# Hybrid attention and conv-GLU block on 8 cores: side products paced by kind, B of the convolution read from its bank by VectorE, the gate tiles' middle tap on ScalarE

**Profile.** How to read it: one execution, slowest core, us unless ns; L and a number is a source line. 1 busy time by engine, 2 the same in 40 slices (tenths; PEclk the granted TensorE clock), 3 DMA queues, 4 the chain that set the end, 5 groups by cost and what they waited for, 6 DMA issues and landing times.

```text
span 2867.1 us, 61866 instructions; the slowest of 8 cores (2836.1 to 2867.1 us)
## 1 busy us (share of the span) xinstructions
PE 2428.7 (85%) x19856; PEld 1353.5 (47%) x19918; DVE 1646.2 (57%) x2736; ACT 1761.3 (61%) x2930; POOL 1021.1 (36%) x971
## 2 busy tenths in 40 slices
PE   6996788867888978887989889888988898899985
PEld 2443444434455544554555445545554554444442
DVE  3552544435773477447744874576467546857573
ACT  3434666666568765775677567656766776426461
POOL 1443101102550155216521651354145314536361
PEclk9998999998999999999999999999999999999997
DMA  7445324453212432243234323432442233366462
GB/s 166 112 105 83 53 48 65 70 97 111 82 58 73 149 115 73 76 152 111 70 100 140 120 75 107 134 102 82 129 140 80 81 123 121 116 236 203 149 209 65
DMA packets 186018, 314.15 MB, mean 110 GB/s; under 512 B 27952, under 2 KB 105264, under 8 KB 184624
## 3 DMA queue, kind: packets, MB, share of 16 engines
q1 hardware_dynamic: 167024, 284.50, 32.6%
q0 software_dynamic: 18688, 25.69, 6.5%
HBM read 289.69 MB, written 65.54 MB: 124 GB/s over the span
## 4 chain that ended last, share of the span: by engine, by line
PE 58%; DVE 19%; issue 10%; ACT 5%; DMA 4%; POOL 3%; DVEq 1%; SPq 0%; ACTq 0%; POOLq 0%
PE PS L918 12%; PE PS L1025 11%; PE PS L1020 9%; PE PS L899 6%; PE PS L981 6%; PE PS L1002 3%; DVE u L1499 3%; ACT pT L1140 2%; DVE g L1499 2%; DVE u L1496 2%; PE PS L867 2%; PE PS L869 2%; DVE g L1496 2%; DVE u L1501 2%; PE PS L863 2%
## 5 line engine op out<-in xcount | busy, mean ns | idle before, releaser
L1140 ACT ACTIVATE pT<-PS,tab 128x512 bf16<-128x512 f32 x1920 | 1184.1, 692 | 602.6 <-PE PS L899 601.3
L1025 PE MATMUL PS<-h,wr 128*128 128x458 bf16 (+1 forms) x3168 | 734.1, 365 | 152.4 <-DVE g L1501 74.7
L918 PE MATMUL PS<-vt,pT 128*128 128x129 bf16 x8192 | 645.9, 225 | 23.9 <-DVE acc L1446 14.9
L918 PEld LDWEIGHTS PS<-vt,pT 128*128 128x128 bf16 x8192 | 526.2, 100 | 220.8 <-issue 131.3
L1025 PEld LDWEIGHTS PS<-h,wr 128*128 128x128 bf16 x3168 | 289.1, 99 | 428.5 <-issue 237.4
L717 POOL TENSOR_TENSOR u<-g,u 128x456 f32<-128x456 f32 (+1 forms) x198 | 238.7, 1206 | 550.6 <-DVE u L1501 531.4
L899 PE MATMUL PS<-qb,kT 64*128 64x256 bf16 x4096 | 337.6, 277 | 76.1 <-ACT pT L1140 57.4
L1020 PE MATMUL PS<-at,wr 128*128 128x456 bf16 (+1 forms) x1584 | 355.4, 367 | 16.0 <-POOL at L732 11.9
L899 PEld LDWEIGHTS PS<-qb,kT 64*128 64x128 bf16 x4096 | 154.3, 95 | 277.2 <-issue 256.3
L732 POOL TENSOR_TENSOR at<-u,sg 128x456 bf16<-128x456 f32 (+1 forms) x198 | 230.5, 1164 | 40.3 <-POOL sg L727 33.5
L981 PE MATMUL PS<-hT,wc 128*128 128x512 bf16 x732 | 188.8, 394 | 54.2 <-ACT bsb L1100 39.7
(11 more groups left out here) (131 smaller groups left out, 2336.2 us busy)
## 6 DMA issues: line engine op xcount, KB each, us to landing
wr<-wup_s SPq DMA_DIRECT2D x396, 256.0 KB, 2.9
wr<-wdn_s SPq DMA_DIRECT2D x144, 224.0 KB, 2.9
wr<-wout_s SPq DMA_DIRECT2D x72, 256.0 KB, 5.1
wr<-wdn_s SPq DMA_DIRECT2D x72, 256.0 KB, 3.4
x_s<-xw SPq DMA_DIRECT2D x8, 1824.0 KB, 7.6
xr<-x_s SPq DMA_DIRECT2D x64, 228.0 KB, 3.5
yT<-res SPq DMA_DIRECT2D x8, 1824.0 KB, 7.4
xt<-xT SPq DMA_DIRECT2D x7, 2048.0 KB, 17.6
```

The costliest lines, as they stand in the source:

```text
L918: ins = e.matmul(obank(m, s), pT[g % NPT][:, m, 256 * u + 128 * s:256 * u + 128 * s + 128], vt[:, ST.kb[g] + u, h, 0:129], start=(ST.first ...
L1025: ins = e.matmul(o[:, 0:n], wt[:, k, :], h2[:, k, 0:n], start=(k == 0), stop=(k == 7))
L1140: e.activation(pT[g % NPT][:, :, 256 * u:256 * u + 256], src[:, :, 256 * u:256 * u + 256], AF.Exp, bias=bias, scale=0.125).then_inc(a_ex, 1)
```

**Old kernel.**

- median time, 3 runs: 2863.22 us (2859.97 to 3137.23)
- the profiled execution: 2869.1 us, its slowest core's span 2867.1 us
- granted clock of the 8 cores: 0.955 to 0.961
- TensorE (PE) busy over the span: 2428.7 us, 85%
- VectorE (DVE): 1646.2 us, 57%
- ScalarE (ACT): 1761.3 us, 61%
- GpSimd (POOL): 1021.1 us, 36%
- convolution beside attention, about 330 to 780 us: TensorE busy 357.7 of 450 us
- channel mixing beside attention, 780 to 2460 us: TensorE busy 1464.1 of 1680 us
- after attention, from about 2460 us: TensorE busy 337.3 of 407 us

**Reference program.**

```python
h = rms_norm(x, g_mix_pre);  u = h @ w_mix_in                      # (4096, 1024) @ (1024, 3072)
b_gate, c_gate, h_in = split(u[..., :1536], 3)
y_conv = group_rms(b_gate * dwconv3(c_gate * h_in, conv_w))        # 8 groups of 64
# differential attention, 4 heads x 2 maps of 64, not causal, bias -slope_h * |t - s|
y_att = 0.8 * rms_norm((softmax1 - lam * softmax2) @ V)
x = x + rms_norm(concat(y_conv, y_att) @ w_mix_out)
h = rms_norm(x, g_ffn_pre)
gate, up = split(dwconv3(h @ w_up, conv_w3, conv_b), 2)            # 2 x 2816 channels
x = x + rms_norm((silu(gate) * up) @ w_down)
```

**Patch.** Three things are edited. `pace` deals 4.5 products a step while a gate or up tile is in turn and 6.5 otherwise, and 5.1 once attention is over; before it was 5.1, and 4.5 in the last chunk of queries and 5.1 after it. In the convolution ScalarE no longer copies B out of its bank: VectorE multiplies the bank itself by `zb` one step earlier, and a column that passes from tile to tile is kept in `bc` instead of GpSimd's carry. For every gate tile ScalarE computes the middle tap and the bias (`act_mid`) at the head of its step, before the exponentials, and VectorE adds the two outer taps; before, this held only for the windows after attention, and behind the exponentials. The copy of `ch` also goes ahead of the exponentials, and the gate work of windows 7 and 8 is one step later on ScalarE and GpSimd.

```diff
-PACE, PACE_LAST = 5.1, 4.5
+PACE_UP, PACE_OTHER, PACE_ALONE = 4.5, 6.5, 5.1
...
     def pace(self):
...
-            credit = min(credit + (PACE_LAST if step // 128 == NCH - 1 else PACE), 8.0)
+            credit = min(credit + (PACE_ALONE if step >= 128 * NCH else PACE_UP if kind in ("g", "u") else PACE_OTHER), 8.0)
...
+                    kind = key[0]
...
         def pool_step(e, step):
...
-                elif kind == "cb" and i < 31:
-                    pool_carry_b(e, i)
...
-            for kind, w, i in BE.on(step - 2):
-                if kind == "u":
-                    pool_t(e, w, i)
-            for kind, w, i in BE.on(step - 5):
-                if kind == "g":
-                    pool_at(e, w, i)
+            for late in range(2):
+                for kind, w, i in BE.on(step - 2 - late):
+                    if kind == "u" and alone(w) == (late == 1):
+                        pool_t(e, w, i)
+            for late in range(2):
+                for kind, w, i in BE.on(step - 5 - late):
+                    if kind == "g" and alone(w) == (late == 1):
+                        pool_at(e, w, i)
...
         def pe_free(e, key):
...
             elif kind == "cb":
-                e.wait_ge(a_b, w + 1)
+                e.wait_ge(v_yb, w + 1)
+                e.wait_ge(v_bc, w + 1)
...
-        def act_conv_b(e, i):
-            key = ("cb", i, 0)
-            e.wait_ge(p_f, BE.count[key])
-            if i >= 2:
-                e.wait_ge(v_yb, i - 1)
-                e.wait_ge(l_cb, i - 1)
-            e.activation(bsb[i % 2][:, 1:513], ps[BE.bank[key]], AF.Copy).then_inc(a_b, 1)
...
         def act_step(e, step):
+            for kind, wi, i in BE.on(step - 1):
+                if kind == "ch":
+                    act_conv_h(e, wi)
+                elif kind == "g":
+                    act_mid(e, (kind, wi, i), g0, a_g)
             if step + 2 < ST.n:
                 act_exp(e, step + 2)
             for key in BE.on(step - 1):
                 kind, wi, i = key
-                if kind == "g" and alone(wi):
-                    act_mid(e, key, g0, a_g)
-                elif kind == "u" and alone(wi):
+                if kind == "u" and alone(wi):
                     act_mid(e, key, u0, a_u)
...
-                elif kind == "ch":
-                    act_conv_h(e, wi)
-                elif kind == "cb":
-                    act_conv_b(e, wi)
...
+            for kind, wi, i in BE.on(step - 5):
+                if kind == "g" and alone(wi):
+                    act_gate1(e, wi, i)
             for kind, wi, i in BE.on(step - 4):
                 if kind == "g" and alone(wi):
-                    act_gate1(e, wi, i)
+                    act_gate(e, wi, i)
             for kind, wi, i in BE.on(step - 3):
-                if kind == "g":
+                if kind == "g" and not alone(wi):
                     act_gate(e, wi, i)
...
         def dve_conv_y(e, i):
+
+            key = ("cb", i, 0)
+            o = ps[BE.bank[key]]
             W = 513 if i % 8 == 7 else 512
+            e.wait_ge(p_f, BE.count[key])
             e.wait_ge(v_z, 3 * i + 3)
-            e.wait_ge(a_b, i + 1)
-            if i > 0:
-                e.wait_ge(l_cb, i)
...
-            e.tensor_tensor(yb[i % 2][:, 0:W], bsb[i % 2][:, 0:W], zb[:, 0:W], op=ALU.mult).then_inc(v_yb, 1)
+            e.tensor_tensor(yb[i % 2][:, 1:W], o[:, 0:W - 1], zb[:, 1:W], op=ALU.mult)
+            if i > 0:
+                e.wait_ge(v_bc, i)
+            e.tensor_tensor(yb[i % 2][:, 0:1], bc[i % 2][:, 0:1], zb[:, 0:1], op=ALU.mult).then_inc(v_yb, 1)
+            if i > 0:
+                e.wait_ge(v_yb, i)
+            if i % 8 == 7:
+                e.memset(bc[(i + 1) % 2][:, 0:1], 0.0).then_inc(v_bc, 1)
+            else:
+                e.tensor_copy(bc[(i + 1) % 2][:, 0:1], o[:, 511:512]).then_inc(v_bc, 1)
...
         def dve_taps(e, key, t, col, c, mid):
...
-            if alone(w):
+            if kind == "g":
+                e.wait_ge(mid, jj + 1)
+            elif alone(w):
                 e.wait_ge(mid, 22 * (w - NCH + 1) + j + 1)
...
         def dve_step(e, step):
...
             for kind, w, i in BE.on(step - 2):
-                if kind == "cb":
-                    dve_conv_y(e, w)
...
                 elif kind == "cc":
                     dve_conv_c(e, w)
+                    dve_conv_z(e, w)
                 elif kind == "cb":
-                    dve_conv_z(e, w)
+                    dve_conv_y(e, w)
```

More of the change, by code:

```diff
@@ L244, in pace @@
         self.left = {"n1": 0, "n2": 0, "n3": 0, "u": 0, "m": 0, "d": 0}
-        step, credit, key, k = 128, 0.0, None, 0
+        step, credit, key, k, kind = 128, 0.0, None, 0, "m"
         ended, bank, held = {6: 0, 7: 0}, None, None
         while self.left["n3"] < NWIN or key is not None:
-            credit = min(credit + (PACE_LAST if step // 128 == NCH - 1 else PACE), 8.0)
+            credit = min(credit + (PACE_ALONE if step >= 128 * NCH else PACE_UP if kind in ("g", "u") else PACE_OTHER), 8.0)
             if step == 128 * NCH:
@@ L365, in turn @@
     return b, jj - 4 if jj >= first + 4 else jj - 2 if b < 2 else None
-def cv_gate(w):
-    return 2 if alone(w) else 3
 def cv_count(jj):
-    return sum(2 * cv_gate(j // 22) for j in range(jj))
+    return sum(4 if alone(j // 22) else 5 for j in range(jj))
 def build_program():
@@ L441, in build_program @@
     chb = [A.alloc(f"chb{i}", [128, 515], F32) for i in range(2)]
-    bsb = [A.alloc(f"bsb{i}", [128, 513], F32) for i in range(2)]
+    bc = [A.alloc(f"bc{i}", [128, 16], F32) for i in range(2)]
     hsb = [A.alloc(f"hsb{i}", [128, 512], F32) for i in range(2)]
@@ L512, in build_program @@
         d_wc = [S("d_wc0"), S("d_wc1")]
-        a_h, a_b, a_ysq, a_bln, a_rb, v_ch, v_z, v_yb, v_yo, l_c0, l_cc, l_cb = (S(x) for x in (
-            "a_h", "a_b", "a_ysq", "a_bln", "a_rb", "v_ch", "v_z", "v_yb", "v_yo", "l_c0", "l_cc", "l_cb"))
+        a_h, a_ysq, a_bln, a_rb, v_ch, v_z, v_yb, v_yo, v_bc, l_c0, l_cc = (S(x) for x in (
+            "a_h", "a_ysq", "a_bln", "a_rb", "v_ch", "v_z", "v_yb", "v_yo", "v_bc", "l_c0", "l_cc"))
         d_yo = [S("d_yo0"), S("d_yo1")]
@@ L690, in pool_carry_c @@
                 e.tensor_copy(b[:, 0:2], a[:, 512:514]).then_inc(l_cc, 1)
-        def pool_carry_b(e, i):
-            a, b = bsb[i % 2], bsb[(i + 1) % 2]
-            e.wait_ge(a_b, i + 1)
-            if i > 0:
[L696 to L700, removed]
         def pool_gsq(e, gi, src):
@@ L762, in pool_pad @@
                 e.wait_ge(l_cc, 31)
-                e.wait_ge(l_cb, 31)
                 e.wait_ge(d_yo[0], 16 * 16)
@@ L785, in pool_step @@
                     pool_carry_c(e, i)
-                elif kind == "cb" and i < 31:
-                    pool_carry_b(e, i)
-                    if i % 8 == 7 and i // 8 < 2:
-                        e.wait_ge(p_f, BE.count["cb", i, 0])
-                        pool_wc(e, i // 8 + 2)
+                elif kind == "cb" and i % 8 == 7 and i // 8 < 2:
+                    e.wait_ge(p_f, BE.count["cb", i, 0])
+                    pool_wc(e, i // 8 + 2)
             for what, w, i in BE.after.get(step, ()):
@@ L832, in pool_program @@
                 e.memset(chb[b][:, 514:515], 0.0).then_inc(l_c0, 1)
-                e.memset(bsb[b][:, 0:1], 0.0).then_inc(l_c0, 1)
+            e.memset(bc[0][:, 0:1], 0.0).then_inc(l_c0, 1)
             for step in range(BE.n):
@@ L954, in pe_free @@
             elif kind == "g":
-                e.wait_ge(v_cv, cv_count(22 * w + i) + cv_gate(w))
+                e.wait_ge(v_cv, cv_count(22 * w + i) + 2)
             else:
@@ L1223, in act_gate @@
             m_ = win(w)[1] - 2
-            e.wait_ge(v_cv, cv_count(jj) + cv_gate(w))
+            e.wait_ge(v_cv, cv_count(jj) + 2)
             b, had = turn(jj)
@@ L1349, in dve_conv_c @@
             if i == 0:
-                e.wait_ge(l_c0, 6)
+                e.wait_ge(l_c0, 5)
             e.wait_ge(a_h, i + 1)
@@ L1506, in dve_u @@
         def dve_u(e, w, j):
-            dve_taps(e, ("u", w, j), u0, 22 + j, cv_count(22 * w + j) + cv_gate(w), a_u)
+            dve_taps(e, ("u", w, j), u0, 22 + j, cv_count(22 * w + j) + 2, a_u)
         def dve_dn(e, w, m):
```

**Effect.** Change in run time: -0.93%.

| | before | after |
|---|---|---|
| median | 2862.56 us | 2837.61 us |
| ratio, 95% interval | | 0.9907 [0.9887, 0.9927] |
| the profiled execution, span of its slowest core | 2869.1, 2867.1 us | 2837.9, 2836.4 us |
| spans of the 8 cores | 2836.1 to 2867.1 us | 2816.0 to 2836.4 us |

The account below looks back on a forecast made before the run. TensorE was taken to bound attention wherever its side products keep their banks. From 2863 us, 55 for bank waits and 20 for the convolution came off, 25 for delayed exponentials went on: 2813 us, range 2765 to 2862 us.

Parts of the forecast that it names:

- a bank kept 0.4 us longer: Attention, pace: a tile's 8 products span 1.78 steps instead of 1.57, giving each bank some 0.4 us more.
- the 55 us: Attention: pace and middle tap together take 55 of 112 us of TensorE's waits for gate and up banks away.
- TensorE's total work being unchanged: Attention, pace: down, output and norm products take up the difference at 6.5 a step; no separate time given.
- less filler would leave the tail worth about nothing: After attention: with less filler left, the tail is worth about nothing either way.
- VectorE would reach its next tile 0.75 us sooner: Attention, gate tiles: moving the middle tap to ScalarE frees VectorE 0.75 us sooner for its next tile.
- the 587 ns of a Tanh of the same shape: Gate tiles in attention: the middle tap should cost ScalarE about 587 ns, as the Tanh does.
- 25 us were charged: Attention, odd steps: the tap delays the exponential by 0.3 us for about 77 of 154 tiles, 25 us in all.
- the even steps: Attention: scores are only being made there, so the tap fits into ScalarE's idle time, 0.65 us a step.
- The strongest way to the other side: Attention: 154 gate taps each delay an exponential 1 us or so, ending near 2925 us; slower by over 2%: 0.06.
- 20 of the 32.0 us of waits on the copy of B were to go: Convolution: TensorE's 32.0 us of waits go, VectorE's reading behind three taps gives some back; 20 us gained.

**Why the prediction was half right.**

The forecast was 2813 us, within 2765 to 2862 us; measured were 2837.6 us, 25 us less than before, with the ratio at 0.9907 [0.9887, 0.9927]. The direction was right, the size was double. What made the outcome is not what the sum was built of. Putting each part of the change back alone moved the ratio by

- the gate tiles' middle tap back on VectorE: from 0.9907 to 0.9975, about 19 us slower, attention (the side products beside it, up to the last exponential) 21.8 us longer;
- the old order of the Tanh and the products of windows 7 and 8: to 0.9963, about 16 us slower, 14.1 us of it in those two windows;
- the old pace: to 0.9861, about 13 us faster, attention 15.6 us shorter;
- the convolution's old copy of B by ScalarE, with the copy of h behind the exponentials and the taps of C * h a step later again: to 0.9909, no difference that can be seen.

So the main causes are two gains, the tap (some 20 us) and the order of the last two windows (some 15 us), and one loss, the pace (some 13 us). These were each undone alone; their sum is 22 to 23 us of 25 us.

**The pace.** The step that failed is that a bank kept 0.4 us longer, at 4.5 products a step, would take waiting away (part of the 55 us), and that TensorE's total work being unchanged, nothing else would follow. Waits on taps between 780 and 2440 us are 103.2 us with the new pace and 102.9 us with the old one, and with the tap on VectorE 123.3 us with the new pace and 123.8 us with the old: the pace took none away, it moved waits from gate banks to up banks. But the total being unchanged said nothing of where the products went. At 6.5 a step the down and output products were done sooner, so that 77 more gate and up products of window 6 were dealt out before attention ended, and only 44 instead of 121 were left for the time in which the last attention rows travel to window 7. TensorE then waits 13.7 us there, at a granted clock of 0.50. Dealing 4.5 a step to everything in the last chunk, as the kernel before did, brought 2819.4 us: attention 22.2 us shorter, the time from the last exponential to window 7 only 1.9 us longer. The prediction's sentence that less filler would leave the tail worth about nothing had the filler in sight and priced only the tail itself, and not the attention that had to do the work in its stead.

**The middle tap.** That taking a tap off VectorE shortens the waits for banks was right: with it alone back on VectorE, those for gate banks were 49.2 us, and with it on ScalarE 18.9 us. The term of 55 us, for it and the pace together, was too large: the waits on taps fell by 20.6 us. The step that was mis-sized is that VectorE would reach its next tile 0.75 us sooner. A tile's wait for its first tap, counted from the load of the weights of its eighth product, was 0.89 us shorter for a gate tile on ScalarE than on VectorE at the same pace (0.92 against 1.81 us), but only 0.22 us shorter for an up tile (1.65 against 1.87 us), and for that no shorter than in the kernel before (1.65 us). VectorE got little of its time back, because it now waits for ScalarE: it idled 110.5 us of 1400 us ahead of the gate tiles' second taps, where it had idled 38.4 us ahead of their first ones, against 82.1 us of taps that it no longer computes. The tap also took 733 ns on ScalarE and not the 587 ns of a Tanh of the same shape. So the up banks, whose three taps stayed on VectorE, were waited for no less: 84.3 us, against 74.1 us with the gate's tap back on VectorE and 61.0 us before. The tap gave some 20 us net. The Trainium skill, "VectorE: DVE Perf Modes", section "The TRN2 errata — SBUF-src ops pay a fixed extra latency per instruction", prices an instruction of ScalarE at 224 cycles and one for each element of a row from SBUF and 172 cycles from PSUM, at 1.2 GHz; by an estimate from that, the Tanh takes 567 ns and the tap from PSUM 523 ns. The trace has 591 and 733 ns: for the Tanh it agrees within 5%, for a tap with a scale and a bias for each partition it doesn't, and the measurement decides.

**The price ahead of the exponentials.** 25 us were charged. The waits on exponentials went from 40.1 to 43.2 us; with the new pace and the tap on VectorE, or behind the exponentials, they were 36.1 us, so the price is some 7 us, as far as waits show it: ScalarE's idle time ahead of the exponentials, 398.9 us in 1400 us, did take the tap up, as was said for the even steps. The strongest way to the other side, 1 us for each of the 154 tiles, did not come about. A loss of that size belongs to the opposite place: with the tap behind the exponentials the kernel took 2973.1 us, 135 us more. The gate's first tap then starts 2.40 us after the load for its eighth product and not 0.92 us, the up tile's 2.31 and not 1.65 us, and between 780 and 2440 us the waits on taps are 187.8 us instead of 104.5 us (mean of 8 cores), those for gate banks alone 103 of 1.19 us each. How the rest of the 135 us comes about was not taken apart.

**The convolution.** 20 of the 32.0 us of waits on the copy of B were to go. They all went, and TensorE waits 32.9 us instead of 45.1 us over the whole convolution, now for VectorE, whose read of the bank stands behind the taps of C * h; TensorE's waits on the convolution's norm grew from 9.8 to 14.4 us. The stage is 1.4 us shorter than with the copy put back, less than the cores differ, and the total the same. Taking away the last wait of a chain left the next one, of nearly its length.

**What was not priced at all.** The prediction had windows 7 and 8 in the diff and gave them no term. There ScalarE runs, in one order, the middle taps that VectorE waits for and the Tanh that waits for VectorE's last tap. With the old order ScalarE waited 57.0 us ahead of Tanhs there, with the new one 32.7 us; a gate tile's middle tap started 7.73 us after the load for its eighth product, with the new one 4.07 us; TensorE stood 7.6 us in three waits near the start of window 7's gate and up products, and with the new order 3.9 us, and the products that follow run faster too, at a granted clock of 1.00 where it had been 0.73 and then 0.88. With the old order alone put back, the time after window 7's first product was 351.4 us against 337.3 us. GpSimd's two products moved with the Tanh, and their share is open.

So 2813 us was forecast from a tap, a pace and a convolution, and 2837.6 us came of a tap, an order and a pace that cost: the total is half of what was forecast, for reasons that are partly others.

**What to carry to other kernels.**

Where work is dealt out as filler, price a change of the pace by two questions: which waits does it shorten (here none: 103.2 us on taps with the new pace, 102.9 us with the old one), and is there still filler when the next transfer with nothing to hide it comes. On an engine that runs in order, an instruction that waits holds up all behind it, so try what frees a bank ahead of what has time or has to wait: here the order of one tap against two exponentials was worth 135 us, and that of a Tanh and its products against the next taps 16 us. When one of several steps goes from one engine to another, the first engine may wait for it: VectorE gave up 746 ns a gate tile and came to the next tile 0.22 us sooner. A wait that a profile puts down to one instruction is worth at most the distance to the next condition behind it.

**What the runs showed of the hardware.**

- ScalarE's Identity from PSUM, 128x456 in float32 with scale and bias for each partition, took 733 ns, more than an exponential of 128x512 from PSUM to bf16 with a bias for each partition (693 ns) and a Tanh of 128x456 from SBUF (591 ns); VectorE's tensor_scalar of the same tap took 746 ns.
- Over 14.5 us in which TensorE was busy 0.58 us, behind 8.2 us in which it did nothing, its granted clock was 0.50, and the 64 products after it took 15.43 us against 12.65 us for the same 64 without the wait.
